# A hybrid decoder layer on one core: triangular inversion in one step over three block rows, and one gate tile moved ahead of it

## The chip, the cores and the metric

The kernel runs on one core of a Trainium2 chip. The metric is the time of one execution on the device, in microseconds (us); smaller is better. The figure for a kernel is the median of its runs.

## The reference

One decoder layer works on 272 prompt rows (16 meta tokens and 256 prompt rows) and 8 sample rows of width 1024. Two recurrent branches (gated DeltaNet with 4 heads, RWKV-7 with 8 heads) run side by side, are merged by sigmoid gates, and are followed by a PEER layer that gathers rows of two expert tables. The part that matters here is the chunked recurrence: for every head and chunk a unit lower triangular matrix must be inverted (or a system with it solved). In the reference it stands as

```
A = where(strict, einsum('bhik,bhjk->bhij', kb, k) * decay, 0) + eye(L)
sol = triangular_solve(A, rhs, left_side=True, lower=True, unit_diagonal=True)
...
ga = sigmoid(P[..., O_GATE:O_GATE + D_MODEL])
gb = sigmoid(P[..., O_GATE + D_MODEL:])
m = ga * (o_dn @ w_up_dn) + gb * (o_rw @ w_up_rw)
```

P is the projection of the normalised input by w_in. The gates ga and gb are 16 tiles of 128 columns of it.

## The kernel before

All engines are programmed by hand, with waits on semaphores written out. SyncE (SP) issues nearly all loads of weights; POOL issues the gathers of the PEER layer; PE is the matrix engine, ACT evacuates PSUM, DVE does elementwise work.

**Chunks and matrices.** The 288 padded rows are 3 chunks of TC = 96 rows. With 12 heads this gives 36 matrices of 96x96. Each is cut into three block rows of 32. The diagonal 32x32 blocks (108 of them) are inverted on DVE, one block a partition, by a substitution of 31 steps (L2288, L2291). For this the blocks go through a buffer in DRAM: SP writes them out (L482), loads them a block a partition, and after the substitution `emit_blocks_out` (L484 to L493) writes the inverses to DRAM and reads them back in nine pieces into xT, the block diagonal start of the 36 transposed inverses.

**Inversion over the block rows.** Two levels follow, with blocks of 32 and of 64. At each level X becomes X - X C X, where C holds the entries of the matrix that couple the blocks of that level. The 36 matrices go in 9 units of 4, so UNITS_INV has 18 entries (two levels). For each unit: PE turns four matrices (`inv_turn`, L1621, transposes at L1629), ACT copies them to xx; DVE multiplies the matrices by the level's mask (`inv_coupling`, L2298, operation at L2304); PE forms C X (`inv_left`, L1633), ACT copies it to yy; PE forms X C X (`inv_right`, L1644), and DVE subtracts it from xT (L2313). Four matmuls are one step of a unit. All matmuls and these transposes but L1629's go through the helper at L1407, so they have that line in the profile; ACT's operations have L1805. An fp32 matmul leaves two records, a transpose one. PE runs the three steps of different units in turn: turn u, left u - 1, right u - 2.

**Gate tiles.** A gate tile is 8 matmuls of 128x128 weights by 264 columns (16 records), evacuated by ACT. w_in's gate columns come in four blocks of four tiles, g0 to g3, all into weight slot 0. Twelve tiles (g0 to g2, the list FILL, L1239) run on PE while DVE does the substitution. g1 and g2 are loaded in halves (IN_HALVES): the first half of the columns is issued when the first two tiles of the block before are done (L1290, L1291), the second when all four are (L1299). g3 is loaded whole, and its four tiles (`gate_tile`, L1666; `gate_out`, L1971) stand after the inversion: tile 0 right after it, before the wait for its last result (L1709, L1710), and tiles 1 to 3 in the loop over the chunks. ACT copies these four tiles, and applies the sigmoid later (`act_rest`, L812).

**Order on SP's queue.** ... second half of g2 (after all of g1), then `emit_blocks_out` (waits for the end of the substitution), then g3 (after all of g2), the sample states out, a wait for the whole inversion (L1279), the states in, and w_up_rw.

**After the inversion** PE does `right_side(0)` (8 matmuls of 96x96 weights by 64 columns), a gate tile, and the recurrence chunk by chunk. Before the inversion DVE does the second half of the sample step (`sample_rwkv`, L601 to L616) and then the first three couplings.

```
for u in range(NU + 2):
    if u < NU:
        inv_turn(u)
    if 1 <= u < NU + 1:
        inv_left(u - 1)
    if u >= 2:
        inv_right(u - 2)
```

## Time and profile before

| what | value |
|---|---|
| median of 3 runs | 1173.3 us (1173.0, 1173.3, 1174.9) |
| profiled execution, first to last instruction | 1172.6 us |
| PE busy / weight loads | 996.6 us (85%) / 567.1 us (48%) |
| DVE busy | 713.3 us (61%) |
| ACT busy | 270.4 us (23%) |
| POOL busy | 515.8 us (44%) |
| mean granted TensorE clock | 0.972 of full |

The profiled execution has no other time than its span; it lies 0.4 to 2.3 us below the three runs. "Busy" counts the time in which an engine has an instruction; PE's is modelled. PEld is PE's weight load, which overlaps the matmuls. The clock is given as a share of 2.4 GHz, so 0.50 is the lower level of 1.2 GHz. A row of the chain of waits says when a piece of work on the path that ends last began, how long it was, and which line and engine did it.

### The profile page before, as it was taken

How to read it: one execution, taken by the hardware profiler on the slowest of the kernel's cores; microseconds unless marked ns; L12 is line 12 of the kernel's file. 1: busy time of each engine (PE TensorE's matmuls, PEld its weight loads, DVE VectorE, ACT ScalarE, POOL GpSimd, SP SyncE). 2: the span in 40 equal slices, each digit the busy share in tenths (PEclk: the TensorE clock that was granted, in tenths of full speed). 3: DMA queues.
4: the chain of work that ended last, by engine and by line, in shares of the span. 5: the costliest groups of instructions: out<-in, count | busy, mean ns of one | idle time of the engine just before them, and what ended most of it. 6: DMA issues, size and time to landing. Idle time of an engine off the chain costs nothing.

```text
span 1172.6 us, 11379 instructions
## 1 busy us (share of the span) xinstructions
PE 996.6 (85%) x3771; PEld 567.1 (48%) x3771; DVE 713.3 (61%) x1879; ACT 270.4 (23%) x644; POOL 515.8 (44%) x580
## 2 busy tenths in 40 slices
PE   6999998989999998997897777777777777777787
PEld 5886676879998554763443222222222222222221
DVE  1025772985273616994757766766776776677553
ACT  2146544015233012211112111111122111111111
POOL 2000100000000004667577677777767777777763
PEclk9989899989997998998999999999999999999999
DMA  8342022450244516999999999999999999999996
GB/s 282 108 149 72 1 75 53 128 172 5 72 159 144 182 70 244 405 375 344 409 409 400 409 410 409 409 410 400 409 402 405 410 409 409 399 409 409 405 365 267
DMA packets 119785, 334.27 MB, mean 285 GB/s; under 512 B 19088, under 2 KB 33267, under 8 KB 119463
## 3 DMA queue, kind: packets, MB, share of 16 engines
q0 software_dynamic: 76032, 276.86, 60.1%
q1 hardware_dynamic: 43562, 56.64, 14.9%
q8 instruction: 31, 0.51, 0.2%
q14 instruction: 28, 0.22, 0.0%
q10 hardware_dynamic: 132, 0.04, 0.0%
HBM read 326.99 MB, written 5.74 MB: 284 GB/s over the span
## 4 chain that ended last, share of the span: by engine, by line
PE 39%; DMA 28%; DVE 13%; POOL 12%; issue 5%; ACT 2%; SPq 0%; DVEq 0%; ACTq 0%; POOLq 0%
PE bank L1407 37%; DMA sb_all<-in_peer_u,idx 14%; DMA sb_all<-in_peer_v,idx 13%; POOL sb_all L586 12%; DVE sb_all L1127 2%; ACT sb_all L1805 2%; DVE sb_all L2291 1%; DVE sb_all L2288 1%; DMA sb_all<-in_w_in 1%; DVE sb_all L1105 1%; DVE sb_all L1103 1%; DVE sb_all L1107 1%; PE bank L1629 1%; ACT L1805 0%; DVE key_i L1075 0%
## 5 line engine op out<-in xcount | busy, mean ns | idle before, releaser
L1407 PE MATMUL bank<-sb_all 128*128 128x512 f32 (+15 forms) x3462 | 963.0, 431 | 151.3 <-DMA sb_all<-in_peer_v,idx 134.7
L1407 PEld LDWEIGHTS bank<-sb_all 128*128 128x128 f32 (+7 forms) x3462 | 537.1, 186 | 571.9 <-DMA sb_all<-in_peer_v,idx 317.5
L1127 DVE CUSTOM_DVE_ANT_0 sb_all<-sb_all,bank 128x1024 f32<-128x1024 f32 x264 | 314.5, 1220 | 186.1 <-DMA sb_all<-in_peer_u,idx 185.8
L586 POOL DMA_INDIRECT sb_all<-in_peer_u,idx x264 | 251.2, 952 | 219.9 <-DVE idx L1111 103.3
L586 POOL DMA_INDIRECT sb_all<-in_peer_v,idx x264 | 251.7, 954 | 90.0 <-issue 65.0
L1805 ACT ACTIVATE sb_all<-sb_all 128x128 f32<-128x128 f32 (+11 forms) x368 | 145.4, 421 | 559.7 <-PE bank L1407 367.6
L1805 ACT ACTIVATE sb_all<-bank 128x264 f32<-128x264 f32 (+16 forms) x183 | 82.9, 468 | 326.1 <-PE bank L1407 279.8
L621 POOL IOTA sb_all<- 128x54 f32 x1 | 0.2, 183 | 166.2 <-PE bank L1407 166.2
L1397 POOL MEMSET sb_all<- 128x3456 f32 x1 | 3.0, 2984 | 134.3 <-DVE sb_all L2202 134.3
L2085 DVE SCALAR_TENSOR_TENSOR sb_all<-sb_all 128x288 f32<-128x288 f32 x14 | 6.1, 512 | 64.0 <-ACT sb_all L1805 64.0
L1805 ACT ACT_TABLE_LOAD x22 | 28.2, 1283 | 7.5 <-DVE sb_all L2223 3.9
L1127 DVE DVE_READ_ACCUMULATOR2_ANT sb_all<- 128x1 f32 x264 | 21.8, 82 | 0.0
L2154 DVE SCALAR_TENSOR_TENSOR sb_all<-sb_all 128x288 f32<-128x288 f32 x36 | 16.1, 508 | 9.1 <-ACT sb_all L1805 9.1
L2313 DVE TENSOR_TENSOR sb_all<-sb_all,bank 96x384 f32<-96x384 f32 x18 | 9.9, 552 | 15.8 <-PE bank L1407 15.8
L1040 DVE TENSOR_TENSOR sb_all<-sb_all,bank 128x512 f32<-128x512 f32 (+1 forms) x6 | 4.1, 683 | 25.0 <-PE bank L1407 25.0
L1105 DVE TENSOR_TENSOR sb_all<-sb_all 128x864 f32<-128x864 f32 x17 | 18.0, 1060 | 0.6
L1103 DVE TENSOR_TENSOR sb_all<-sb_all 128x864 f32<-128x864 f32 x17 | 18.0, 1059 | 0.6
L1107 DVE TENSOR_REDUCE sb_all<-sb_all 128x16 f32<-128x864 f32 x17 | 17.9, 1055 | 0.6
L1213 DVE SCALAR_TENSOR_TENSOR sb_all<-sb_all 128x1024 f32<-128x1024 f32 x8 | 10.3, 1285 | 12.4 <-DMA sb_all<-in_peer_v,idx 12.4
L2263 DVE TENSOR_TENSOR sb_all<-bank,sb_all 96x192 f32<-96x192 f32 x12 | 4.1, 339 | 19.5 <-PE bank L1407 19.5
L1065 DVE MAX8 sb_all<-sb_all 128x8 f32<-128x128 f32 x34 | 8.2, 284 | 10.5 <-ACT sb_all L1805 10.5
L1805 ACT ACTIVATE sb_all<-bank,sb_all 96x128 f32<-96x128 f32 (+5 forms) x39 | 13.3, 416 | 5.2 <-PE bank L1407 4.3
(231 smaller groups left out, 412.4 us busy)
## 6 DMA issues: line engine op xcount, KB each, us to landing
sb_all<-in_w_in SPq DMA_DIRECT2D x9, 2048.0 KB, 7.9
sb_all<-in_peer_wq SPq DMA_DIRECT2D x4, 2048.0 KB, 17.6
sb_all<-in_w_in SPq DMA_DIRECT2D x5, 1024.0 KB, 5.2
sb_all<-in_peer_u,idx POOLq DMA_INDIRECT x264, 10.7
sb_all<-in_peer_v,idx POOLq DMA_INDIRECT x264, 11.0
out<-sb_all SPq DMA_DIRECT2D x8, 512.0 KB, 4.6
sb_all<-in_w_out SPq DMA_DIRECT2D x2, 2048.0 KB, 8.3
sb_all<-in_x_prompt SPq DMA_DIRECT2D x4, 512.0 KB, 4.0
```

The lines of the kernel that those rows point to most:

```text
L586: pool.indirect_dma_start(ring[at % 8], None, table[0], bass.IndirectOffsetOnAxis(ap=idx[:, c:c + 1], axis=0)).then_inc(landed[at % 8], 16)
L1103: k(tt(onehot, iota.unsqueeze(1).broadcast_to([128, PT, NCAND]), row(posf, 128, PT, NCAND), ALU.is_equal))
L1105: k(tt(onehot, onehot, cidx.unsqueeze(1).broadcast_to([128, PT, NCAND]), ALU.mult))
L1107: k(v.tensor_reduce(eidf, onehot, AX, ALU.add))
L1127: v.tensor_tensor_reduce(uring[i % 8], uring[i % 8], x, 1.0, 0.0, ALU.mult, ALU.add, hdot[:, u % 2, j:j + 1]).then_inc(u_free, 1)
L1213: stt(htok[:, 1, :], vring[at_ % 8], wgt[:, 1, i % PT:i % PT + 1], htok[:, 1, :], ALU.mult, ALU.add).then_inc(v_added, 1)
L1407: return nc.tensor.matmul(out, lhsT, rhs, start=start, stop=stop, **kw)
L1629: ins = nc.tensor.transpose(psv(u % 2, TC, TC, at=TC * n), xT[0:TC, 12 * g + 4 * q + n, :], ident[0:TC, 0:TC])
L1805: return nc.scalar.activation(out, in_, func, **kw)
L2154: step(stt(x, pre[:, f, j:j + NP], pc("conv", 12 * j + f), x, ALU.mult, ALU.add))
L2288: step(tt(t, ublk[:, 0:k, k].unsqueeze(2).broadcast_to([108, k, n]), vblk[:, k, k:32].unsqueeze(1).broadcast_to([108, k, n]), ALU.mult))
L2291: ins = tt(vblk[:, 0:k, k:32], vblk[:, 0:k, k:32], t, ALU.subtract)
```

## The change

1. **One step in place of two levels.** UNITS_INV has 9 entries. The coupling is all of the matrix below the 32x32 diagonal blocks. With Y = -C X, xT gets X + X Y + X Y Y, of which the last term is only one 32x32 block a matrix. `inv_right` becomes `inv_once` (four matmuls with the same 96x96 weights by 64 columns, the columns that can change) and `inv_twice` (four matmuls of 64x32 weights by 32 columns). ACT's copy to yy has scale -1; ACT gets a third copy a unit, to zz (64 partitions x 4 x 32), which is inv_twice's right operand. DVE adds in two steps: 96 partitions x 256 elements, a wait for it, then 32 partitions x 128. The next coupling is made before these and no longer after. The product uses three PSUM banks in turn in place of two. PE's loop has one stage more: turn u, left u - 1, once u - 2, twice u - 3.
2. **A gate tile is moved.** Tile 0 of g3 is the 13th entry of FILL, before the inversion, and leaves its place after it. ACT applies the sigmoid to it at once; one sigmoid later goes. The last four gate tiles change places in SBUF.
3. **g3 comes in halves.** SP issues its first half after two tiles of g2 and before the blocks go out, and its second after all four and after `emit_blocks_out`.
4. **Setup.** One mask in place of two is cleared and built on POOL; it takes as many of the shaping instructions as the two did.

```
@@ -192,7 +192,7 @@
-                        (E + 4096, E + 4096 + NX, LV + 512, X + 512)[n - 12], NX)
+                        (X + 512, E + 4096, E + 4096 + NX, LV + 512)[n - 12], NX)
@@ -209,11 +209,12 @@
         yy = view(E + 2304, 12, TC)
+        zz = view(LV, 12, 32)
         xT = view(B, 36, TC)
...
         bTs = [bT, view(W + SLOT + 3 * 2304, 12, TC), view(G + 8 * NP, 12, TC)]
-        UNITS_INV = [(l, g, q) for l in (LEVELS - 1, LEVELS) for g in range(3) for q in range(3)]
+        UNITS_INV = [(g, q) for g in range(3) for q in range(3)]
         NU = len(UNITS_INV)
@@ -247,7 +248,7 @@
-        IN_HALVES = ("g1", "g2")
+        IN_HALVES = ("g1", "g2", "g3")
@@ -396,14 +397,14 @@
             2, 1, 2, 2, 2, 2, 3, 1, 1, 3, 3, 1, 6, 6, 6)
-        svt_ready, sroot, syt_used, gates_ready, pst_ready, oroot, tokd_ready, keys_ready = series(
-            sem("act_signals2"), 6, 1, 1, 1, 1, 1, 1, 4)
+        svt_ready, inv_part, sroot, syt_used, gates_ready, pst_ready, oroot, tokd_ready, keys_ready = series(
+            sem("act_signals2"), 6, 9, 1, 1, 1, 1, 1, 1, 4)
         xn2T_ready, score_free, query_used = (Signal(sem(n), 0) for n in ("xn2T_ready", "score_free", "query_used"))
...
         (par_t, cache_t, ba_ready, shift_t, lora_ready, norm_ready, gsum_ready, norm_back, bonus_sum, qk_sum, conv_t,
-            vtok_t, q_back, gb_ready, k_back, kq_ready, tok_t, prw_t, rwm_ready, kq_sum) = series(sem("pe_signals"),
-            1, 1, 1, 4, 12, 1, 1, 4, 4, 1, 3, 3, 4, 3, 4, 6, 6, 6, 12, 1)
+            vtok_t, q_back, gb_ready, k_back, kq_ready, tok_t, prw_t, rwm_ready, kq_sum, inv_sum) = series(sem("pe_signals"),
+            1, 1, 1, 4, 12, 1, 1, 4, 4, 1, 3, 3, 4, 3, 4, 6, 6, 6, 12, 1, 9)
         ct = view(E + 3456, 12, TC)
@@ -812,7 +813,6 @@
             step(fn(view(E + 4096, 2 * NX), view(E + 4096, 2 * NX), ACT.Sigmoid))
-            step(fn(gates(14), gates(14), ACT.Sigmoid))
             fn(gates(15), gates(15), ACT.Sigmoid).then_inc(gates_ready.sem, 1)
@@ -1236,7 +1236,7 @@
-        FILL = [(name, f) for name in ("g0", "g1", "g2") for f in range(4)]
+        FILL = [(name, f) for name in ("g0", "g1", "g2") for f in range(4)] + [("g3", 0)]
@@ -1279,8 +1279,6 @@
-                if name == "g3":
-                    emit_blocks_out(sp)
@@ -1289,6 +1287,8 @@
                         sp.dma_start(wslot[slot][:, :, 0:256], src[:, :, 0:256]).then_inc(w_landed[1], 16)
+                    if name == "g3":
+                        emit_blocks_out(sp)
                     sp.wait_ge(*freed[before])
@@ -1337,7 +1337,7 @@
             for t, v in ((ones, 1.0), (halves, 0.0), (incl, 1.0), (strict, 1.0),
-                         (level[:, LEVELS - 1:, :], 0.0), (reset, 1.0), (ba, 0.0), (prw[:, :, 0:1 + PAD], 0.0),
+                         (level[:, LEVELS, :], 0.0), (reset, 1.0), (ba, 0.0), (prw[:, :, 0:1 + PAD], 0.0),
                          (pre[:, :, 0:3 + PAD], 0.0), (xnT[:, :, 0:PAD], 0.0)):
@@ -1355,13 +1355,9 @@
             odd = []
-            for l in (LEVELS - 1, LEVELS):
-                b = 1 << l
-                if TC % (2 * b) == 0:
-                    odd.append((level[:, l, :].rearrange("p (m s r) -> p m s r", s=2, r=b)[:, :, 1, :], b, TC // (2 * b)))
-                else:
-                    n = min(b, TC - b)
-                    odd.append((level[:, l, b:b + n].rearrange("p (m r) -> p m r", m=1), b, 1))
+            for b in (32, 64):
+                n = min(b, TC - b)
+                odd.append((level[:, LEVELS, b:b + n].rearrange("p (m r) -> p m r", m=1), b, 1))
             for v, b, m in odd:
@@ -1620,9 +1616,7 @@
-                l, g, q = UNITS_INV[u]
-                if u >= 9:
-                    pe.wait_ge(inv_z_used, u - 8)
+                g, q = UNITS_INV[u]
                 if u >= 2:
@@ -1641,27 +1635,40 @@
-            def inv_right(u):
-
-                l, g, q = UNITS_INV[u]
+            def inv_once(u):
+
+                g, q = UNITS_INV[u]
                 pe.wait_ge(inv_y_used, u + 1)
-                if u >= 2:
-                    pe.wait_ge(inv_z_used, u - 1)
+                if u == 2:
+                    pe.wait_ge(proj_used, 43)
+                if u >= 3:
+                    pe.wait_ge(inv_z_used, u - 2)
                 for n in range(4):
-                    ins = mm(psv(4 + u % 2, TC, TC, at=TC * n), yy[0:TC, 4 * (u % 3) + n, :], xT[0:TC, 12 * g + 4 * q + n, :])
+                    ins = mm(psv(4 + u % 3, TC, 64, at=TC * n + 32), yy[0:TC, 4 * (u % 3) + n, :],
+                             xT[0:TC, 12 * g + 4 * q + n, 32:TC])
                 ins.then_inc(inv_z, 1)
+
+            def inv_twice(u):
+
+                pe.wait_ge(inv_part.sem, inv_part.at(u + 1))
+                for n in range(4):
+                    m = 4 * (u % 3) + n
+                    ins = mm(psv(4 + u % 3, 32, 32, at=4 * TC + 32 * n), yy[0:64, m, 0:32], zz[0:64, m, :])
+                ins.then_inc(inv_sum.sem, 1)
...
             pe.wait_ge(inv_out, 16 * 9)
-            for u in range(NU + 2):
+            for u in range(NU + 3):
                 if u < NU:
...
                     inv_left(u - 1)
-                if u >= 2:
-                    inv_right(u - 2)
-
-            pe.wait_ge(proj_used, 42)
+                if 2 <= u < NU + 2:
+                    inv_once(u - 2)
+                if u >= 3:
+                    inv_twice(u - 3)
+
+            pe.wait_ge(proj_used, 43)
@@ -1706,7 +1713,6 @@
-            gate_tile(0, 6)
@@ -1953,19 +1959,23 @@
                 tile[0] += 1
-            for u in range(NU + 1):
+            for u in range(NU + 2):
                 if u < NU:
...
                     fn(xx[0:TC, 4 * (u % 3):4 * (u % 3) + 4, :], psv(u % 2, TC, 4, TC)).then_inc(inv_x_used, 1)
-                if u >= 1:
+                if 1 <= u < NU + 1:
                     act.wait_ge(inv_y, u)
                     if u >= 4:
-                        act.wait_ge(inv_z, u - 3)
-                    w = (u - 1) % 3
-                    fn(yy[0:TC, 4 * w:4 * w + 4, :], psv(2 + (u - 1) % 2, TC, 4, TC)).then_inc(inv_y_used, 1)
-            act.wait_ge(inv_z, NU)
+                        act.wait_ge(inv_sum.sem, inv_sum.at(u - 3))
+                    w = 4 * ((u - 1) % 3)
+                    fn(yy[0:TC, w:w + 4, :], psv(2 + (u - 1) % 2, TC, 4, TC), scale=-1.0).then_inc(inv_y_used, 1)
+                if u >= 2:
+                    act.wait_ge(inv_z, u - 1)
+                    w = 4 * ((u - 2) % 3)
+                    fn(zz[0:64, w:w + 4, :], psv(4 + (u - 2) % 3, 64, 4, TC)[:, :, 64:TC]).then_inc(inv_part.sem, 1)
+            act.wait_ge(inv_sum.sem, inv_sum.at(NU))
             act.wait_ge(inv_c, NU)
@@ -2009,7 +2019,6 @@
-            gate_out(0, 6)
@@ -2297,22 +2306,24 @@
-                l, g, q = UNITS_INV[u]
+                g, q = UNITS_INV[u]
                 if u >= 3:
...
                 tt(ct[0:TC, w:w + 4, :], bTs[g][0:TC, 4 * q:4 * q + 4, :],
-                   level[0:TC, l, :].unsqueeze(1).broadcast_to([TC, 4, TC]), ALU.mult).then_inc(inv_c, 1)
+                   level[0:TC, LEVELS, :].unsqueeze(1).broadcast_to([TC, 4, TC]), ALU.mult).then_inc(inv_c, 1)
...
             for u in range(NU):
-                l, g, q = UNITS_INV[u]
-                dve.wait_ge(inv_z, u + 1)
-                x4 = xT[0:TC, 12 * g + 4 * q:12 * g + 4 * q + 4, :]
-                tt(x4, x4, psv(4 + u % 2, TC, 4, TC), ALU.subtract).then_inc(inv_z_used, 1)
+                g, q = UNITS_INV[u]
                 if u + 3 < NU:
                     inv_coupling(u + 3)
+                dve.wait_ge(inv_sum.sem, inv_sum.at(u + 1))
+                x4 = xT[0:TC, 12 * g + 4 * q:12 * g + 4 * q + 4, :]
+                step(tt(x4[:, :, 32:TC], x4[:, :, 32:TC], psv(4 + u % 3, TC, 4, TC)[:, :, 32:TC], ALU.add))
+                step.sync()
+                tt(x4[0:32, :, 64:TC], x4[0:32, :, 64:TC], psv(4 + u % 3, 32, 4, 32, at=4 * TC), ALU.add).then_inc(inv_z_used, 1)
```

## Rows read from the trace of the kernel before

**Rows 1.** The page: the span, and the chain that ended last by engine.

```profile
span 1172.6 us, 11379 instructions
...
PE 39%; DMA 28%; DVE 13%; POOL 12%; issue 5%; ACT 2%; SPq 0%; DVEq 0%; ACTq 0%; POOLq 0%
```

**Rows 2.** The chain of waits, 250 to 560 us: start, length, what.

```profile
256.34 1.22 DVE sb_all L616
...
258.08 1.60 PE bank L1407 x8
...
260.31 2.56 PE bank L1407 x16
...
285.59 0.33 PE bank L1629 x4
285.92 1.36 PE bank L1407 x16
...
287.61 48.46 PE bank L1407 x416
...
549.30 20.24 DMA sb_all<-in_peer_u,idx
```

**Rows 3.** Timeline, 244 to 295 us: start, length, engine, operation, idle before.

```profile
243.75 7.28 PE L1407 MATMUL bank<-sb_all 128*128 128x264 f32 x32
...
255.85 1.49 PE L1629 MATMUL bank<-sb_all 96*96 96x96 f32 x8 [4.82 <-DMA sb_all<-inverse]
...
256.74 0.49 ACT L1805 ACTIVATE sb_all<-bank 96x384 f32<-96x384 f32 x1 [5.27 <-PE bank L1629]
...
257.48 1.48 DVE L2304 TENSOR_TENSOR sb_all<-sb_all 96x384 f32<-96x384 f32 x3
...
291.18 0.55 DVE L2313 TENSOR_TENSOR sb_all<-sb_all,bank 96x384 f32<-96x384 f32 x1 [0.27 <-PE bank L1407]
...
294.85 0.39 ACT L1805 ACTIVATE sb_all<-bank 128x264 f32<-128x264 f32 x1 [4.68 <-PE bank L1407]
```

**Rows 4.** Stretches: us, PE, PEld, DVE, ACT, POOL busy, clock, DMA, GB/s.

```profile
254.00:255.00 1.00, 0.00 (x0) 0.00 (x0) 1.00 (x1) 0.00 (x0) 0.00 (x0) 0.54 0.63 99
...
264.00:265.00 1.00, 1.00 (x12) 1.00 (x12) 0.00 (x0) 0.37 (x2) 0.00 (x0) 0.84 0.06 25
...
268.00:289.00 21.00, 21.00 (x252) 21.00 (x251) 12.28 (x25) 12.18 (x25) 0.00 (x0) 1.00 0.00 1
```

**Rows 5.** Groups by line and shape: count, busy us, mean ns.

```profile
L1407 PE MATMUL bank<-sb_all 96*96 96x64 f32 x190 | 17.2, 247 | 0.0
...
L1407 PE MATMUL bank<-sb_all 128*8 128x8 f32 x16 | 0.6, 172 | 0.0
...
L2419 DVE TENSOR_TENSOR sb_all<-sb_all,bank 64x256 f32<-64x256 f32 x4 | 1.7, 421 | 2.2 <-PE bank L1407 2.1
...
L1805 ACT ACTIVATE sb_all<-bank 128x128 f32<-128x128 f32 x4 | 1.1, 278 | 5.7 <-PE bank L1407 5.7
```

**Rows 6.** SP's queue at two of its issues; the stretches of their transfers.

```profile
236.83 0.37 SPq L1299 DMA_DIRECT2D sb_all<-in_w_in  x1
246.51 0.33 SPq L487 DMA_DIRECT2D inverse<-sb_all  x1
...
238.50:241.00 2.50, 2.50 (x13) 2.13 (x12) 2.31 (x6) 0.39 (x1) 0.00 (x0) 1.00 1.02 362
...
247.00:249.00 2.00, 2.00 (x11) 1.70 (x10) 1.97 (x3) 0.39 (x1) 0.00 (x0) 1.00 0.62 213
```

**Rows 7.** Three stretches elsewhere, columns as in Rows 4; a row of PE's timeline.

```profile
181.00:183.00 2.00, 1.27 (x12) 0.92 (x10) 0.00 (x0) 1.75 (x6) 0.00 (x0) 1.00 0.00 0
...
203.00:204.00 1.00, 1.00 (x9) 1.00 (x8) 0.76 (x3) 0.00 (x0) 0.00 (x0) 0.50 1.07 217
...
352.00:355.00 3.00, 3.00 (x16) 3.00 (x16) 0.41 (x3) 0.00 (x0) 0.00 (x0) 0.50 1.03 369
...
201.88 8.45 PE L1407 MATMUL bank<-sb_all 128*128 128x32 f32 x59 [2.29 <-DVE sb_all L2264]
```

## The prediction

> **What bounds the kernel now.** I began with the chain of waits of the page: PE holds 39% of it and DMA 28% [rows 1]. The chain in order of time says where each of them reigns. From 549 us on it follows gathers of the expert tables, which start when the token mixer has delivered; nothing there has a fixed time of its own, so what is saved before it should reach the end whole. Before that the chain is DVE's until 257.6 us (the second half of the sample step), then PE's without a gap through the inversion and the recurrence [rows 2]. In the inversion each unit takes 1.69 us: 0.33 us for four transposes, 1.36 us for eight matmuls [rows 2]. Over 268 to 289 us PE was busy 21.0 of 21.0 us, DVE and ACT 12.3 and 12.2 [rows 4]. PE's own instructions are the limit, and removing them is worth their full length.
>
> Three facts at the edges matter. PE's last fill tile ends at 251.0 us and PE is idle 4.8 us until the blocks are back at 255.85; the first matmul of the inversion proper starts at 258.08, released by DVE's first coupling [rows 2, 3]. The granted clock falls from 2.4 to 1.2 GHz in that pause and comes back in the slice of 264 to 265, whose mean of 0.84 puts the return at about 264.3 [rows 4]. And ACT takes up the moved gate tile's result at 294.85 us, after DVE's last subtraction has ended at 291.7 [rows 3]: the tile, not DVE, sets when `right_side(0)` can start, about 294.7.
>
> A check of the method: 18 units x 1.36 = 24.5, 16 turns after 258.08 x 0.33 = 5.3, and 3.1 for the 6.2 us at the lower clock (the same sixteen records took 2.56 us there [rows 2]) give 32.9, so 291.0; with 3.6 for the tile, 294.6. The trace has 294.7.
>
> **The change part by part.**
>
> *Left products and turns.* 9 x 0.68 = 6.1 us, and 7 turns after 258.08 x 0.33 = 2.3.
>
> *Once.* The same 96x96 weights, 64 columns in place of 96. The recurrence has this shape: 190 records, 95 matmuls, in 17.2 us, 0.181 us each, against 0.170 for 96 columns [rows 2, 5]. Fewer columns buy nothing at these weights. Four matmuls cost 0.72, nine units 6.5 us. If cost went with columns it would be 0.45 a unit, the lower end, 2.4 us less in all. The Trainium skill (TensorE: Matmul & The Clock Gate, "Back-to-back issue gap") gives an isolated matmul a gap in proportion to its columns, and by it the sum would be those 2.4 us lower; this trace does not bear it out for this shape, 0.181 against 0.170 us.
>
> *Twice.* No row has 64x32 weights by 32 columns. Nearest below are 8x8 matmuls, 16 records in 0.6 us, so 0.30 us for eight; above is the 0.72 us of Once [rows 5]. The weights are a third of Once's, so I take 0.32: 2.9 us in all, and up to 3.6 more for the range.
>
> *Clock.* As before, low from 258.08 to 264.3: 3.1 us.
>
> *Drain.* The last Twice waits for ACT's copy of 128 elements a partition, 0.28 us [rows 5], with some 0.2 us of handover, while PE has the Twice before it to do: 0.2 us of stall. Then DVE's two adds stand bare, as no tile covers them: some 0.1 of handover, 0.42 (the 64x256 row), as much at most for the second, which has half its elements (I take 0.28), and 0.1 to PE: 0.9 us [rows 5].
>
> *The moved tile.* 3.6 us of PE go from the path after the inversion and lie in the 4.8 us of idleness before it: 251.0 to 254.6. If that cover were gone (weights late, or the blocks back sooner) it would cost up to 3.6. The sigmoid on ACT ends near 255.1, before the first turn. The sigmoid dropped in `act_rest` is beside PE and DVE work.
>
> *SP's queue.* The first half of g3 is issued once two tiles of g2 are done, 251.03 - 2 x 3.56 = 243.9 us [rows 3]. The second half of g2, issued at 236.83, moved mostly in 238.5 to 241.0 [rows 6], so this one moves in about 245.6 to 248.3 and is there before 251.0. It stands ahead of the blocks on the same queue: SP waits for PE's tile there, with the block transfer behind it, but that wait ends 2.6 us before the blocks can go at 246.51 [rows 6]. The write of the inverses moved in 247.0 to 249.0 at 213 GB/s [rows 6]; overlapping with the rest of the load at some 362 GB/s it ends about 0.6 us later (nothing to 1.5). The turns and ACT's first copy can slip by 0.8 us (256.74 + 0.49 against 258.08) before they replace DVE as what the first left product waits for [rows 3]. I take 0, range 0 to 0.7. The second half of g3 is issued at about 255 and is half the size of what was sent there before; its tile is due at 281. The states in and the sample outputs behind L1279 start earlier with everything else.
>
> *ACT and DVE in the loop.* ACT per unit 0.49 + 0.49 + 0.28 = 1.3, DVE 0.55 + 0.42 + 0.28 = 1.25 with a wait between; PE needs 0.33 + 0.68 + 0.72 + 0.32 = 2.05. DVE's adds have more than a PE round before Once needs the bank again. Both stay covered. POOL's setup changes by nothing that PE waits for.
>
> Sum: 6.1 + 2.3 + 6.5 + 2.9 + 3.1 = 20.9, so PE ends at 279.0; plus 0.2 and 0.9: `right_side(0)` at 280.1 in place of 294.7. **14.6 us less**: 1158.0 against the profiled 1172.6. The profiled execution lies 0.7 under the median of the runs shown (1173.3), so 1158.7.
>
> **The rivals.** They turn on the clock, since 17.8 us of PE work double in price at 1.2 GHz.
>
> 1. *It does not fall.* The pause of 4.8 us becomes two, 1.25 us (254.6 to 255.85) and 1.6 (256.5 to 258.08), with eight transposes between. For it: in 181 to 183 us PE was busy 1.27 of 2.00 us and kept 2.4 GHz. Against it: PE paused 2.29 us before 201.88, and at 203 the clock was at 0.50 [rows 7]. It gives 3.1 us more: 1155.6. The Trainium skill's rule (same page, "Why this matters for your kernels") is that long idle gaps between bursts throttle and short ones don't, which favours this case.
> 2. *It falls and stays down: slower.* At 352 to 355 us PE was busy 3.00 of 3.00 us with two-column matmuls, and the clock stayed at 0.50 [rows 7], while ninety-six columns brought it back at 264.3. Once and Twice, bound by their weights or their issue, lie between. If it never returns during the inversion, 17.8 becomes 35.6 and `right_side(0)` starts at 294.8, the whole gain gone; and it runs on low, with its 1.4 us and the next tile's 3.6 doubled in part. That adds 1 to 5 us: 1175.5. The point of decision is the end of the inversion: low beyond it is a loss.
> 3. *Late return, or handovers.* The clock returns one or two stretches later than before, or PE waits 0.3 to 0.5 us a unit for ACT or DVE: 3 to 10 us of the gain go, 1165. For the handovers speaks only that there are three a unit in place of two.
> 4. *The change doesn't do what it says*, the tile not hidden: 3.6 us back, 1162.3. The spare times above speak against it; it lies within the range of the others and gets no chance of its own.
>
> **How the numbers follow.** As forecast 0.36, no fall 0.26, late 0.16, stays down 0.22. The likeliest gives 1158.7 us; its own range, from the unknown costs, is 1156 to 1163. The range of 8 in 10 goes down to 1154 (no fall, Once cheaper) and up to 1174, which takes in the late case and the better part of the last and leaves out some 0.17. A measurement of this kernel can tell about 0.2% (2.3 us) from no change. Faster: 0.36 + 0.26 + 0.13 of the late case = 0.75. Within: 0.03 of it and 0.07 of the last = 0.10. Slower: 0.15.
>
> **What would show it.** Right: PE busy from 251 to 254.6 with 264-column matmuls; the first left product still at 258.1; units of about 2.05 us at full clock, with 64-column matmuls at 0.18 us each; `right_side(0)` at about 280; from there the recurrence as before, 14.6 us earlier. Twice is mis-sized if a unit takes 2.4. Rival 1 shows as a clock of 1.00 in 255 to 258, rival 2 as 0.50 past 270 with units of about 4 us, rival 3 as PE idle on ACT or DVE in each unit. The forecast is wrong altogether if the first left product waits for the blocks beyond 259, or if the gathers don't start earlier by what the inversion gave.

## The result: 1176.8 us, no gain and a small loss

| | before | after |
|---|---|---|
| median of 11 runs each | 1173.39 us (1170.19 to 1176.66) | 1176.83 us (1174.19 to 1179.56) |
| ratio, 95% interval | | 1.0028 [1.0016, 1.0041] |
| profiled execution, first to last instruction | 1172.6 us | 1177.7 us |
| mean granted clock | 0.972 | 0.961 |
| PE busy | 996.6 us | 1001.7 us |
| DVE / ACT busy | 713.3 / 270.4 us | 706.5 / 263.7 us |

The forecast was 1158.7 us, 1154 to 1174; the result lies above the range, where rival 2 (it falls and stays down, 1175.5) had put it. The kernel issues fewer matmuls, 3663 records in place of 3771, and PE is busy for 5.1 us longer. The clock says why. The page of after, its span, its row of granted clock in 40 slices of 29.4 us, and the engines of its chain (before: [rows 1]):

```profile
span 1177.7 us, 11101 instructions
...
PEclk9989899985897999999999999999999999999999
...
PE 33%; DMA 28%; DVE 19%; POOL 12%; issue 6%; ACT 2%; SPq 1%; DVEq 0%; ACTq 0%; POOLq 0%
```

The ninth and tenth slices (235.5 to 294.4 us) show an 8 and a 5. The timeline of after, SP's queue and PE through the inversion; before stands in [rows 3] and [rows 6]:

```profile
238.24 0.37 SPq L1299 DMA_DIRECT2D sb_all<-in_w_in  x1
245.36 0.37 SPq L1289 DMA_DIRECT2D sb_all<-in_w_in  x1
247.90 0.33 SPq L488 DMA_DIRECT2D inverse<-sb_all  x1
253.13 4.44 SPq L493 DMA_DIRECT2D sb_all<-inverse  x9
...
234.71 21.30 PE L1403 MATMUL bank<-sb_all 128*128 128x264 f32 x95
259.43 1.49 PE L1623 MATMUL bank<-sb_all 96*96 96x96 f32 x8 [3.42 <-DMA sb_all<-inverse]
260.95 1.57 PE L1403 MATMUL bank<-sb_all 96*96 96x96 f32 x8
...
269.97 3.27 PE L1403 MATMUL bank<-sb_all 96*96 96x96 f32 x24
273.17 0.88 PE L1623 MATMUL bank<-sb_all 96*96 96x96 f32 x4
273.84 3.28 PE L1403 MATMUL bank<-sb_all 96*96 96x96 f32 x24
...
295.54 4.10 SPq L514 DMA_DIRECT2D sb_all<-in_state_dn  x4
...
295.65 8.65 PE L1403 MATMUL bank<-sb_all 96*96 96x64 f32 x31 [1.13 <-DVE sb_all L2326]
```

Three readings. The moved tile is where it should be: fill matmuls run to 256.0 us and the turns begin at 259.43, so it is hidden whole. The blocks came later: 11.5 us after their write's issue at 247.90, where before needed 9.3 (246.51 to 255.85). And a unit takes 3.87 us (269.97 to 273.84) where 2.05 was forecast. The stretches of after, columns as in [rows 4]:

```profile
258.00:259.00 1.00, 0.00 (x0) 0.00 (x0) 1.00 (x2) 0.00 (x0) 0.00 (x0) 0.97 0.38 63
259.00:260.00 1.00, 0.57 (x4) 0.60 (x5) 1.00 (x3) 0.00 (x0) 0.00 (x0) 0.50 0.74 124
...
260.00:296.00 36.00, 34.84 (x253) 33.05 (x251) 9.86 (x27) 11.21 (x27) 0.00 (x0) 0.50 0.15 56
296.00:303.00 7.00, 7.00 (x27) 5.97 (x27) 0.33 (x2) 0.59 (x1) 0.00 (x0) 0.50 0.99 247
303.00:304.00 1.00, 1.00 (x5) 0.80 (x5) 0.00 (x0) 0.00 (x0) 0.00 (x0) 0.84 1.18 287
304.00:305.00 1.00, 1.00 (x9) 0.91 (x8) 0.00 (x0) 0.39 (x1) 0.00 (x0) 1.00 0.37 83
```

The chain of waits of after, where DVE's sample step stood in it before [rows 2]:

```profile
247.90 5.21 DMA inverse<-sb_all
...
257.09 2.20 DMA sb_all<-inverse
259.30 0.14 issue
259.43 1.49 PE bank L1623 x8
260.92 0.03 issue
260.95 1.57 PE bank L1403 x8
```

So the blocks are now what the inversion waits for. (The shares of the chain also shift from PE to DVE. That shift lies from 296 us on, where the experts' DVE work at L1127 takes places that PE had. As the list below shows, it can explain no more than some tenths of a microsecond.)

In 260 to 296 us PE was busy 34.84 of 36.00 us, at 1.2 GHz throughout. Before came back to 2.4 GHz at about 264.3 [rows 4]; after did only at 303.3, within the gate tile of 264-column matmuls that follows `right_side(0)`.

To sort the 5.1 us between the two profiled executions I use three marks of each trace: the issue of g2's second half by SP (236.83 in before, 238.24 in after), the first left product, and the issue of the states by SP, which waits for DVE's last add (291.76 in before, 295.54 in after; in before the gate tile stands between it and `right_side(0)` at 294.7).

- Ahead of the first mark: +1.4 us. The change has little there, and it is not of one sign: the same mark falls anywhere from 235.5 to 239.7 in the profiles below, with the slices in which the clock dips in the first 200 us.
- First mark to first left product: 21.25 to 22.71, +1.46.
- First left product to `right_side(0)`: 36.6 to 34.7, -1.9, where the forecast had 36.6 to 22.0.
- `right_side(0)` to the end: 877.9 to 882.05, +4.15, of which 3.8 is half of the 7.65 us at the lower clock behind 295.65.

Without the first item that is +3.7 us; the medians say 1.0028 x 1173.4, which is +3.3 (1.9 to 4.8).

### The profile page after: what moved, and what is told of

It is laid out like the page before. It is cut to its first block, busy times and chain, and to the rows that moved or that the text cites. A ratio compares the mean times of both kernels' runs of the same rounds, so it can differ in the third digit from the quotient of the medians.

```text
span 1177.7 us, 11101 instructions
## 1 busy us (share of the span) xinstructions
PE 1001.7 (85%) x3663; PEld 570.4 (48%) x3663; DVE 706.5 (60%) x1870; ACT 263.7 (22%) x634; POOL 517.8 (44%) x580
## 4 chain that ended last, share of the span: by engine, by line
PE 33%; DMA 28%; DVE 19%; POOL 12%; issue 6%; ACT 2%; SPq 1%; DVEq 0%; ACTq 0%; POOLq 0%
PE bank L1403 31%; DMA sb_all<-in_peer_u,idx 18%; POOL sb_all L587 12%; DMA sb_all<-in_peer_v,idx 9%; DVE sb_all L1127 5%; ACT sb_all L1811 2%; DVE sb_all L1105 1%; DVE sb_all L1103 1%; DVE sb_all L1107 1%; DVE sb_all L2300 1%; DVE sb_all L2297 1%; DMA sb_all<-in_w_in 1%; DVE key_i L1075 1%; PE bank L1623 1%; DVE sb_all L1068 1%
## 5 line engine op out<-in xcount | busy, mean ns | idle before, releaser
L1403 PE MATMUL bank<-sb_all 128*128 128x512 f32 (+17 forms) x3390 | 967.3, 440 | 151.9 <-DMA sb_all<-in_peer_v,idx 134.9
L1403 PEld LDWEIGHTS bank<-sb_all 128*128 128x128 f32 (+5 forms) x3390 | 541.3, 191 | 573.9 <-DMA sb_all<-in_peer_v,idx 318.4
L1127 DVE CUSTOM_DVE_ANT_0 sb_all<-sb_all,bank 128x1024 f32<-128x1024 f32 x264 | 314.7, 1220 | 185.7 <-DMA sb_all<-in_peer_u,idx 185.4
L1811 ACT ACTIVATE sb_all<-sb_all 128x128 f32<-128x128 f32 (+10 forms) x367 | 145.0, 421 | 562.9 <-PE bank L1403 369.9
L1811 ACT ACTIVATE sb_all<-bank 128x264 f32<-128x264 f32 (+17 forms) x174 | 76.5, 455 | 334.3 <-PE bank L1403 291.6
L1127 DVE DVE_READ_ACCUMULATOR2_ANT sb_all<- 128x1 f32 x264 | 21.7, 82 | 0.0
L1213 DVE SCALAR_TENSOR_TENSOR sb_all<-sb_all 128x1024 f32<-128x1024 f32 x8 | 10.3, 1284 | 12.7 <-DMA sb_all<-in_peer_v,idx 12.7
L2324 DVE TENSOR_TENSOR sb_all<-sb_all,bank 96x256 f32<-96x256 f32 x9 | 3.8, 417 | 23.6 <-PE bank L1403 23.6
```

The lines of the kernel that those rows point to most:

```text
L1127: v.tensor_tensor_reduce(uring[i % 8], uring[i % 8], x, 1.0, 0.0, ALU.mult, ALU.add, hdot[:, u % 2, j:j + 1]).then_inc(u_free, 1)
L1403: return nc.tensor.matmul(out, lhsT, rhs, start=start, stop=stop, **kw)
L1811: return nc.scalar.activation(out, in_, func, **kw)
```

## Experiments

**Theory C**: the clock falls in the pause as it did before, and the narrow matmuls of Once and Twice (64 and 32 columns beside the 96 of turns and left products) then keep it at 1.2 GHz although PE never rests. **Theory D**: the moved tile, its load in halves or the third handover in each unit makes the loss, and the clock follows from waits. The runs can be read in one table; the marks are those above, in us of each kernel's own profile. The ratio comes from the runs of before that were made beside each kernel, and can differ by 0.1% from the quotient of the medians shown. The marks are those of one execution: e3's was the fastest of its four, 1159.32 us with a mean clock of 0.975, where two of the others needed 1164.5 us at 0.970.

| kernel | median us | ratio to before, 95% | mark to first left | first left to states | states to end |
|---|---|---|---|---|---|
| before | 1173.2 to 1173.8 | 1 | 21.25 | 33.68 | 880.8 |
| after | 1176.83 | 1.0028 [1.0016, 1.0041] | 22.71 | 34.59 | 882.2 |
| e1_once_96 | 1165.43 | 0.9922 [0.9899, 0.9946] | 22.86 | 22.25 | 879.7 |
| e2_tile_back | 1176.34 | 1.0026 [1.0008, 1.0044] | 21.23 | 34.61 | 881.1 |
| e3_two_tiles | 1163.0 | 0.9914 [0.989, 0.9937] | 22.95 | 19.89 | 879.0 |
| e4_tile_only | 1173.78 | 0.9997 [0.9978, 1.0017] | 22.72 | 32.86 | 878.2 |
| e5_two_tiles_96 | 1160.82 | 0.9888 [0.9858, 0.9917] | 22.33 | 20.13 | 879.0 |
| e6_filler | 1161.38 | 0.9899 [0.9871, 0.9927] | 22.34 | 19.88 | 879.1 |
| e7_fill_behind | 1155.96 | 0.9846 [0.9814, 0.9877] | 22.33 | 19.89 | 874.1 |
| e8_quarter | 1165.95 | 0.9922 [0.9896, 0.9949] | 21.24 | 23.39 | 881.0 |
| e9_twice_twice | 1163.96 | 0.9914 [0.9899, 0.9929] | 22.33 | 21.92 | 878.8 |
| e10_pieces | 1156.61 | 0.9852 [0.9837, 0.9866] | 22.33 | 19.89 | 874.9 |
| e11_two_levels_warm | 1168.69 | 0.9956 [0.9942, 0.9971] | 22.70 | 30.72 | 875.4 |
| e12_before_narrow | 1200.28 | 1.0227 [1.021, 1.0244] | 21.26 | 56.26 | 883.5 |

### One size: Once over 96 columns

```diff
-                    ins = mm(psv(4 + u % 3, TC, 64, at=TC * n + 32), yy[0:TC, 4 * (u % 3) + n, :],
-                             xT[0:TC, 12 * g + 4 * q + n, 32:TC])
+                    ins = mm(psv(4 + u % 3, TC, TC, at=TC * n), yy[0:TC, 4 * (u % 3) + n, :],
+                             xT[0:TC, 12 * g + 4 * q + n, :])
```

> Only Once changes: 96 columns in place of 64, at the same weights; the 32 added columns are computed and not used. Theory C (the clock stays at 1.2 GHz because Once and Twice stream few columns for the time they take, and all else follows from it): more work for PE, and yet the clock comes back within some 10 us of the first left product, units go from 3.88 to about 2.05 us, and the time is 1160 to 1168. Theory D (the clock is beside the point; the moved tile, its half load ahead of the blocks, and the three handovers a unit cost what the shorter inversion gave): the time is the changed kernel's 1176.8 or a little more.

1165.43 us, 11 less than after. More columns are streamed, and the inversion takes 22.25 us in place of 34.59. The stretches of this kernel (columns as in [rows 4]):

```profile
262.00:266.00 4.00, 3.97 (x26) 3.68 (x24) 0.56 (x1) 1.82 (x4) 0.00 (x0) 0.50 1.05 365
266.00:267.00 1.00, 1.00 (x8) 1.00 (x8) 0.00 (x0) 0.49 (x1) 0.00 (x0) 0.50 0.72 295
267.00:268.00 1.00, 1.00 (x14) 1.00 (x14) 0.00 (x0) 0.69 (x2) 0.00 (x0) 0.99 0.06 25
268.00:290.00 22.00, 20.87 (x241) 19.09 (x240) 9.28 (x25) 8.67 (x22) 0.00 (x0) 1.00 0.19 50
```

The clock falls in the same pause (here 3.58 us) and is back 6 us after the turns begin (in before it took 8.5). The pause, the moved tile, the halves and the handovers are all those of after: theory D has nothing left to explain.

### The parts alone

e4_tile_only is before with the moved tile and g3 in halves, e2_tile_back is after without them (the one-step inversion alone). The core of each edit, against before and against after:

```diff
-        FILL = [(name, f) for name in ("g0", "g1", "g2") for f in range(4)]
+        FILL = [(name, f) for name in ("g0", "g1", "g2") for f in range(4)] + [("g3", 0)]
...
-            gate_tile(0, 6)
```

```diff
-        IN_HALVES = ("g1", "g2", "g3")
+        IN_HALVES = ("g1", "g2")
...
-        FILL = [(name, f) for name in ("g0", "g1", "g2") for f in range(4)] + [("g3", 0)]
+        FILL = [(name, f) for name in ("g0", "g1", "g2") for f in range(4)]
...
+            gate_tile(0, 7)
             pe.wait_ge(inv_z_used, NU)
```

> The kernel before with tile 0 of g3 moved and g3 in halves, but the inversion in two levels as it was. Theory C: the clock falls in the pause and comes back early in the inversion as it did, since nearly all matmuls have 96 columns; the tile gives 3.6 us and the late blocks take about 1.5 back: 1170 to 1172. Theory D (the move is what costs): 1175 or more.

> The one-step inversion alone: the first tile of g3 stands behind the inversion again, g3 comes whole. Theory C (narrow matmuls keep a clock that has fallen at 1.2 GHz): the blocks are back 2 us sooner than in after, units of 3.9 us at 0.50 again; then the tile of eight 264-column matmuls, up to 7 us at the low clock, 1.1 of it beside DVE's adds, brings the clock back before right_side(0), so that the 3.8 us which after lost behind it do not come: about 1177, 1174 to 1181, not faster than before by anything that can be told. Theory D (the moved tile and its weights did the harm, the inversion is as cheap as forecast): units of 2.1 us, right_side(0) at about 284, 1162.

The tile alone changes nothing that can be told (0.9997, where I had expected 1170 to 1172 us and got 1173.78). In the profiles the first left product comes 1.47 us later, the tile's 3.6 us behind the inversion are gone, and from the first mark to the end e4 is 2.0 us shorter than before; the interval of its ratio, 0.2% to each side, takes in that much. The inversion alone is as slow as the whole change (1.0026), with units of 3.87 us and 34.61 us from the first left product to the states, as in after. The whole effect is the inversion's, and in it the clock's.

### The converse: before with narrow right products

The first 32 columns of a right product are zero in both levels, so they can be left out.

```diff
-                    ins = mm(psv(4 + u % 2, TC, TC, at=TC * n), yy[0:TC, 4 * (u % 3) + n, :], xT[0:TC, 12 * g + 4 * q + n, :])
+                    ins = mm(psv(4 + u % 2, TC, 64, at=TC * n + 32), yy[0:TC, 4 * (u % 3) + n, :],
+                             xT[0:TC, 12 * g + 4 * q + n, 32:TC])
...
-                tt(x4, x4, psv(4 + u % 2, TC, 4, TC), ALU.subtract)
+                tt(x4[:, :, 32:TC], x4[:, :, 32:TC], psv(4 + u % 2, TC, 4, TC)[:, :, 32:TC], ALU.subtract)
```

> Before with its right products over 64 columns (the 32 dropped ones are zero in them), everything else as it was: two levels, the tile behind the inversion, g3 whole. One size changed. At full clock it costs and gives nothing (0.181 against 0.170 us). If one narrow kind in three is enough to hold a fallen clock at 1.2 GHz, units stay at some 3 us: 20 us and more are lost before the states are fetched, partly kept short by the tile behind: 1185 to 1192. If it needs more narrow work than that (after had Once and Twice narrow beside Left and turns), the clock returns as in before or a few us later: 1173.5 to 1177.

1200.28 us, 2.3% slower than before, by leaving work out. A row of PE's timeline, late in its inversion, and two stretches:

```profile
301.98 2.71 PE L1407 MATMUL bank<-sb_all 96*96 96x96 f32 x16
```

```profile
260.00:315.00 55.00, 55.00 (x349) 55.00 (x349) 14.26 (x33) 16.56 (x34) 0.00 (x0) 0.50 0.09 36
...
319.00:321.00 2.00, 2.00 (x11) 1.60 (x11) 0.00 (x0) 0.00 (x0) 0.00 (x0) 0.83 1.19 290
```

PE was busy 55.00 of 55.00 us and kept 1.2 GHz. Eight matmuls take 2.71 us, twice the 1.36 of before [rows 2], and the 18 units 56.26 us in place of 33.68. A unit has eight matmuls and four transposes; with four of the matmuls narrow the fallen clock stayed down through all 18 units. I had expected 1185 to 1192 for that case, less than the 22.6 us lost in the units and the 2.7 behind the states come to. As in after, the return comes with the gate tile. The Trainium skill ("TensorE: Matmul & The Clock Gate", "Why this matters for your kernels") advises to keep TensorE busy without a break to reach its full rate. Here being busy did not bring it back; with 96 columns in place of 64 it came back, here as in e1.

### No fall: the pause filled

e6_filler repeats eight 264-column matmuls behind the last fill tile, their result unread; e3_two_tiles puts useful work there, the second tile of g3, which stood behind `right_side(0)` (the mask moves inside `level` to make room for its result). The edit of e6, then the core of e3's:

```diff
+            pe.wait_ge(proj_used, 42)
+            for k in range(KT):
+                mm(psv(7, 128, NX), wslot[0][:, k, 128:256], xnT[:, k, T0:NC], start=k == 0, stop=k == KT - 1)
```

```diff
-        FILL = [(name, f) for name in ("g0", "g1", "g2") for f in range(4)] + [("g3", 0)]
+        FILL = [(name, f) for name in ("g0", "g1", "g2") for f in range(4)] + [("g3", 0), ("g3", 1)]
...
-                    gate_tile(1, 0)
```

> After tile 0 of g3 PE repeats eight matmuls of 128x128 weights by 264 columns whose result nobody reads; nothing else changes. It is 3.6 us of work for nothing in the pause before the blocks are back. Theory C: the clock does not fall, and the time is 1155 to 1160. Theory D: 1177, or some tenths more where the filler reaches past the blocks' return.

> Tiles 0 and 1 of g3 both stand before the inversion (the first half of g3 holds both), so that PE has 7.1 us of 264-column matmuls where it was idle from 256.0 to 259.4 us; tile 1 leaves the recurrence. Theory C: the clock is at 2.4 GHz when the inversion starts and stays, units take about 2.05 us, right_side(0) starts some 15 us earlier than in the changed kernel (295.7) and the tile's 3.6 us go too, with 4 us less for what ran at the low clock after it: 1152 to 1156. Theory D: 3.6 us at most from the tile, 1173 to 1177.

Adding 3.6 us of useless matmuls to after takes 15 us off it (1161.38 us, where I had expected 1155 to 1160). e3 came to 1163.0, for which I had expected 1152 to 1156. The same narrow matmuls run at 2.4 GHz when the clock has not fallen before they begin. Stretches of e3_two_tiles:

```profile
258.00:278.00 20.00, 18.98 (x246) 17.87 (x244) 8.80 (x23) 10.80 (x27) 0.00 (x0) 1.00 0.26 92
278.00:279.00 1.00, 0.55 (x7) 0.58 (x7) 0.92 (x3) 0.00 (x0) 0.00 (x0) 1.00 0.00 0
279.00:281.00 2.00, 2.00 (x18) 2.00 (x17) 0.12 (x1) 0.59 (x1) 0.00 (x0) 0.72 0.61 156
281.00:289.00 8.00, 8.00 (x43) 8.00 (x42) 1.38 (x2) 0.59 (x1) 0.00 (x0) 0.50 0.92 226
```

So the inversion takes 19.89 us. What the forecasts for these two runs left out is that the clock falls now where it did not in before: at about 280, behind PE's wait of 1.12 us for DVE's two bare adds. With the recurrence's 64- and 128-column matmuls behind it, it stays low to 290. e6, where the gate tile follows, has it low for 3.4 us only (282.5 to 286.0).

### The wait behind the inversion filled too

```diff
+            for k in range(4):
+                mm(psv(7, 128, NX), wslot[0][:, k, 128:256], xnT[:, k, T0:NC], start=k == 0, stop=k == 3)
             pe.wait_ge(inv_z_used, NU)
```

> e3_two_tiles with four repeated 264-column matmuls, their result unread, between the last Twice and right_side(0), where PE waits 1.1 us for DVE. They take 1.8 us, so right_side(0) starts 0.7 to 1.0 us later (279.3). If the low clock of 280 to 290 in e3 comes from that wait on top of narrow matmuls, it is gone and its 5 us with it: 1159. If the wait has no part in it, the clock falls all the same and the time is 1164.

1155.96 us, a ratio of 0.9846 [0.9814, 0.9877], the best of all; from the states to the end it needs 874.1 us in place of e3's 879.0. Its stretches:

```profile
258.00:278.00 20.00, 19.66 (x249) 18.58 (x249) 8.93 (x25) 10.73 (x27) 0.00 (x0) 1.00 0.26 94
...
281.00:290.00 9.00, 9.00 (x97) 8.93 (x95) 2.23 (x4) 1.96 (x4) 0.00 (x0) 1.00 0.84 206
```

In 9 us 97 records, where e3 had 43 in 8 us. Filling a wait of 1.12 us at this place took 5 us off the trace, by what the clock did behind it. I had expected 1159.

### What the one-step inversion is worth at full clock

e11_two_levels_warm is before with the two tiles ahead of the inversion and the four filler matmuls behind it: the core of the edit is e3's and e7's, on before's two levels.

```diff
-        FILL = [(name, f) for name in ("g0", "g1", "g2") for f in range(4)]
+        FILL = [(name, f) for name in ("g0", "g1", "g2") for f in range(4)] + [("g3", 0), ("g3", 1)]
...
-            gate_tile(0, 6)
+            for k in range(4):
+                mm(psv(7, 128, NX), wslot[0][:, k, 128:256], xnT[:, k, T0:NC], start=k == 0, stop=k == 3)
             pe.wait_ge(inv_z_used, NU)
```

> Before's two-level inversion with all that e7_fill_behind adds (two tiles of g3 ahead of it, four repeated matmuls behind it). What is the one-step inversion worth when the clock stays at 2.4 GHz? By the terms: 18 x 1.36 + 16 x 0.33 = 29.8 us from the first left product, where e7 takes 19.9 to DVE's last add, so some 10 to 11 us more than e7: 1166.5. If the two-level form loses less than that, the one-step form was oversold; if more than 13, it was undersold.

30.72 us from the first left product to the states against 19.89: the one step is worth 10.8 us there. The medians are 12.7 us apart (1168.69, where I had expected 1166.5). The prediction's own terms give 11.9: 29.8 us of PE work and 0.9 behind it for two levels, 17.8 and some 1.0 for one step. The 1.1 us between them are priced in the next section. So the saving in PE work was nearly all there. Before's two levels themselves gain 0.4% from the two tiles' new place and the filler; their clock does not fall either (1.00 in 258 to 292).

### Two prices: Once and Twice

```diff
-                for n in range(4):
+                for n in (0, 1, 2, 3, 0, 1, 2, 3):
                     m = 4 * (u % 3) + n
                     ins = mm(psv(4 + u % 3, 32, 32, at=4 * TC + 32 * n), yy[0:64, m, 0:32], zz[0:64, m, :])
```

> e3_two_tiles with each of the four Twice matmuls of a unit issued twice (the second writes the same again). The price of Twice at full clock, which no row of before shows: the unit of 2.17 us in e3 grows by it. My prediction's 0.32 us a unit gives 2.49 us, 2.9 us in all, 1164 to 1166. At the price of Once, 0.72, it gives 2.89 us and 6.5 us in all, 1169. If the many narrow matmuls make the clock fall inside the inversion, units of over 4 us follow and the time is above 1173.

> As e3_two_tiles, with Once over 96 columns. What do the 32 columns cost at full clock? By the trace of before (0.170 us for 96 columns, 0.181 for 64): nothing, units of 2.17 us as in e3, right_side(0) at 278.5. If the columns cost: 4 x 32 columns at 2.4 GHz, 0.05 us each matmul, 0.2 us a unit, 1.9 us in all. e3's clock was low for 10 us behind right_side(0); if that came from the narrow matmuls ahead of it, it goes or starts later here and the time is 1158 to 1161; if it comes from what stands behind right_side(0), it stays and the time is 1163.

Groups of e3_two_tiles, 258.5 to 278 us, by shape; Twice's group in e9_twice_twice; and the turns of two units in a row, one after the other, in e5_two_tiles_96 and in e11_two_levels_warm:

```profile
L1402 PE MATMUL bank<-sb_all 96*96 96x96 f32 x72 | 7.7, 249 | 0.3 <-ACT sb_all L1809 0.3
L1402 PE MATMUL bank<-sb_all 96*96 96x64 f32 x72 | 7.4, 246 | 0.0
L1402 PE MATMUL bank<-sb_all 64*32 64x32 f32 x72 | 3.9, 195 | 0.0
```

```profile
L1402 PE MATMUL bank<-sb_all 64*32 64x32 f32 x144 | 6.0, 194 | 0.0
```

```profile
262.74 0.54 PE L1622 MATMUL bank<-sb_all 96*96 96x96 f32 x4
...
264.93 0.54 PE L1622 MATMUL bank<-sb_all 96*96 96x96 f32 x4
```

```profile
278.38 0.49 PE L1627 MATMUL bank<-sb_all 96*96 96x96 f32 x4
...
280.07 0.49 PE L1627 MATMUL bank<-sb_all 96*96 96x96 f32 x4
```

Two records are one matmul. The times of the groups overlap (with 3.7 us of turns they make 22.7 us, in a stretch in which PE was busy for 18.8), so they give no price of one kind. The length of a unit does. *Once:* 2.17 us a unit with 64 columns (e3), 2.19 with 96 (e5); a third of the columns less saves 0.02 us. *Twice:* a unit of e5 is a unit of e11 with four Twice matmuls added, 2.19 against 1.69 us (rows above), so Twice costs 0.50 us a unit. The second set in e9 lengthens the unit from 2.17 to 2.42. So a Twice matmul costs 0.06 us behind its own kind, and the switches to and from its shape some 0.25 us a unit more. What these consist of was not tried. e5 also answers where e3's low clock behind `right_side(0)` comes from: it is there with Once at 96 columns too (0.50 from 281 to 289), so Once's width does not make it. Its time, 1160.82 us, is in the range that I had given to the other case (1158 to 1161; 1163 with the low clock); here the trace decides, not the time.

### The blocks' delay, and a pause of 1.4 us

e8_quarter is e1 with g3's first piece one tile wide, issued a tile of g2 sooner. e10_pieces is e7 with its two tiles in two such pieces. The core of each edit:

```diff
-                        sp.wait_ge(freed[before][0], freed[before][1] - 2)
-                        sp.dma_start(wslot[slot][:, :, 0:256], src[:, :, 0:256]).then_inc(w_landed[1], 16)
+                        part = 128 if name == "g3" else 256
+                        sp.wait_ge(freed[before][0], freed[before][1] - 4 + part // 128)
+                        sp.dma_start(wslot[slot][:, :, 0:part], src[:, :, 0:part]).then_inc(w_landed[1], 16)
```

```diff
+                        if name == "g3":
+                            sp.wait_ge(freed[before][0], freed[before][1] - 3)
+                            sp.dma_start(wslot[slot][:, :, 0:128], src[:, :, 0:128]).then_inc(w_landed[1], 16)
+                        at = 128 if name == "g3" else 0
                         sp.wait_ge(freed[before][0], freed[before][1] - 2)
-                        sp.dma_start(wslot[slot][:, :, 0:256], src[:, :, 0:256]).then_inc(w_landed[1], 16)
+                        sp.dma_start(wslot[slot][:, :, at:256], src[:, :, at:256]).then_inc(w_landed[1], 16)
```

> e1_once_96 with g3's first piece one tile wide (half the bytes) and issued one tile of g2 sooner, about 241.8, so that it has moved before the inverses are written at some 247.9. Theory: the write and the reads of the blocks took 5.2 us in after against 3.2 before because of the load beside them. Then they take about 3.3, the turns begin 2 us sooner (259.0), the first left product stays with DVE or ACT at about 260.5 to 260.9, and the time is 1163.4; with the pause that short the clock may not fall at all, 3 us less again, 1160. If the contention was not with that load, nothing moves: 1165.4.

> e7_fill_behind with the first two tiles of g3 loaded in two pieces of one tile, the first issued one tile of g2 sooner. Half the bytes are then out of the way before the inverses are written. Between write and reads lay 3.2 us without a load beside them (before, e2, e8) and 5.1 to 5.6 with 1 MB beside them; here I expect 3.2 to 4.2. The first left product, 22.3 us behind the issue of g2's second half in e7 and 21.2 in before, comes to 21.3 to 21.8: 0.5 to 1.0 us less than e7_fill_behind, 1155.2.

The timeline of e8_quarter, SP and PE, and its stretches:

```profile
249.39 0.33 SPq L488 DMA_DIRECT2D inverse<-sb_all  x1
252.56 4.43 SPq L493 DMA_DIRECT2D sb_all<-inverse  x9
...
258.88 0.84 PE L1624 MATMUL bank<-sb_all 96*96 96x96 f32 x8 [1.39 <-DMA sb_all<-inverse]
260.96 1.52 PE L1404 MATMUL bank<-sb_all 96*96 96x96 f32 x8 [1.25 <-DVE sb_all L2314]
```

```profile
260.00:261.00 1.00, 0.04 (x1) 0.04 (x1) 1.00 (x3) 0.29 (x1) 0.00 (x0) 1.00 1.05 395
261.00:262.00 1.00, 1.00 (x7) 1.00 (x8) 0.85 (x2) 0.00 (x0) 0.00 (x0) 0.54 1.05 395
262.00:268.00 6.00, 6.00 (x41) 6.00 (x40) 0.56 (x1) 2.58 (x6) 0.00 (x0) 0.51 0.72 250
```

From write to reads lie 3.17 us. Over the kernels it is 3.16 to 3.18 where no load runs beside it (before, e2, e8, e12), 5.23 in after and 4.9 to 5.6 wherever 1 MB was issued 2.5 us ahead of the write, 4.01 in e10 with half of that. So the delay of 2.07 us in after is that load's. Without it the first left product waits for DVE again, 21.24 us behind the mark, as in before. The Trainium skill ("DMA: Bandwidth & Descriptors", "Two DMAs through the same engine are not ordered") has the descriptors of one queue start in order. From that I take it that a small write stands behind what was issued before it; the 5.23 against 3.17 us agree, but would do so too if the write only shared the engines with the load, and no run separates the two.

The time did not follow, for two reasons (1165.95 us, where I had expected 1163.4 or less, and 1165.4 if nothing moved). PE's pauses were near those of my rival 1, 1.39 and 1.25 us with eight transposes between, and the clock fell all the same, at 261. So the expectation behind rival 1, that pauses as short as these leave the clock up, did not hold here. And it fell a second time behind `right_side(0)`, to 292, where e1 in its profile had been spared; e8's eight runs spread from 1159.85 to 1168.14. What decides in one execution whether such a wait brings the clock down is open.

e10 shows a miss of another kind: its reads followed the write 1.1 us sooner than in e7 (4.01 against 5.08 us) and the first left product did not move, 22.33 us in both. There the turns begin when PE has finished the second tile, not when the blocks land.

## Why the prediction was wrong

**The step that failed** is "*Clock.* As before, low from 258.08 to 264.3: 3.1 us". The low stretch went on from 259 to 303.3. From the first left product to the states it took 34.59 us against 19.89 for the same instructions at full clock (e3): 14.7 us where 3.1 stood, and 4.15 us behind `right_side(0)`, 3.8 of them the clock's, where nothing stood. That is 11.6 and 4.15 us beyond the forecast. With 1.46 for the first left product and 1.1 for Twice and Once, both below, it makes 18.3 us. The profiled execution missed its forecast of 1158.0 by as much, once the 1.4 us ahead of the first mark are taken off; the medians, 1176.8 and 1158.7, lie 18.1 apart. The clock alone took more than the whole forecast gain of 14.6. I had carried the return of the clock over from before as if it belonged to the place, while it hung on the 96-column matmuls that the change replaces. e12, one size changed in before, shows it without the rest of the change. The profile had the hint: full occupation at 0.50 with two-column matmuls [rows 7]. I gave it 0.22 because 64 and 32 columns seemed nearer to 96 than to 2. There was a second one in the same working: I had found that 64 columns take as long as 96, and did not ask what the clock would do then.

**Rival 2** is what came, at 1176.8 for 1175.5. Its mechanism was right; that its time is so near is in part luck. It doubled 17.8 us of PE work to 35.6, but a unit took 3.87 us for 2.17, 1.78 times as long, and the stretch from the first left product to the last Twice 33.6 us: 2.0 less. The first left product's 1.46 us and 4.15 us behind the inversion, in the upper part of its 1 to 5, made up for it. **Rival 1** could not be had by the transfer alone (e8); it takes PE work in the pause (e3, e6). **Rival 3**, handovers, has no place: behind the first left product PE waited for ACT or DVE in no unit of any kernel; nor was the return merely late. **Rival 4**, the tile not hidden, is refuted by the 3.42 us of idleness behind it.

**Terms that held.** *Left products and turns*: a unit of two levels at full clock is 1.69 us in e11 as in before. *Once* is about as dear as 96 columns, 0.02 us a unit less (e3, e5), as the 0.181 against 0.170 had it. *Drain* and adds: 1.13 us of wait, forecast 0.2 + 0.9. *The moved tile* is hidden, and worth little alone (e4: 0.9997): its 3.6 us are gone from behind the inversion, and the first left product, later by 1.47 us, gives part of them back.

**Terms that were mis-sized.** *Twice* costs 0.50 us a unit, not 0.32, which is 1.6 us in nine units; *Once*, 0.66 for 0.72, gives 0.5 of it back. The unit is 2.17 us for 2.05, 1.1 us in nine. *SP's queue*: I put the blocks' delay at 0.6 us, at most 1.5, and it was 2.07; less the slack of 0.8 that leaves 1.3, and the first left product came 1.46 later, not 0. I had let the write start at once beside the load and priced only the bytes in the way, at their rate. With the clock returning as forecast, these two would have made 1161.3 out of 1158.7. e1 is the nearest real case: from the first mark to the end it needs 10.9 us less than before, which is 1162.5, and its ratio puts it at 1161.5 to 1167.1.

## What to carry to other kernels

A change that makes TensorE's instructions smaller can change what its clock does: before counting the gain at 2.4 GHz, look at which stretch the clock falls in, and at which matmuls brought it back there; if the change replaces those, cost the case in which it never comes back, and run it with the pause filled beside it. Short waits just ahead of a stretch of small matmuls are worth filling, with work from behind that stretch or, where there is none, with matmuls that nobody reads: here 3.6 us of them gave 15 us back (e6), and 1.8 us of them at a second place took 5 us off the rest of the trace (e7). And a small transfer on the critical path wants no large one issued just ahead of it on its queue.

## What was not expected of the hardware

- PE busy for 55.00 of 55.00 us at a granted clock of 0.50 (e12), where the one edit gives half of its matmuls 64 columns in place of 96. In before the same 0.50 ended some 8 us after the turns began.
- The same instructions hold 2.4 GHz once they begin in it: e3's inversion ran 20 us at 1.00, after's 36 us at 0.50.
- Behind a wait of 1.12 us the clock fell to 0.50 at 280 us in e3, and so it did in e5 and e6; no fall came in e7, where the wait was filled. But e1 had the same wait of 1.13 us and kept 1.00, so such a wait does not decide it alone.
- A matmul of 64x32 weights by 32 columns costs PE 0.06 us behind its own kind, and 0.12 in the mean of a unit that switches shapes (0.50 us for four).
